# The state space tables of a two-block kernel: V and W as whole products with powers of a, K from a block diagonal operand, the small chain moved

### What does this kernel compute?

```python
def s5_mixer(u, lam_re, lam_im, log_step, b_re, b_im, c_re, c_im, d, glu_w, glu_b):
    lr = jnp.minimum(lam_re, -1e-4); li = lam_im
    step = jnp.exp(log_step)[:, None]
    mag = jnp.exp(lr * step); ang = li * step
    abr = mag * jnp.cos(ang); abi = mag * jnp.sin(ang)
    nr = abr - 1.0; ni = abi
    den = lr * lr + li * li
    cr = ((nr * lr + ni * li) / den)[..., None]
    ci = ((ni * lr - nr * li) / den)[..., None]
    bbr = cr * b_re - ci * b_im
    bbi = cr * b_im + ci * b_re
    bu_r = jnp.einsum('blgh,gph->blgp', u, bbr)
    bu_i = jnp.einsum('blgh,gph->blgp', u, bbi)
    _, _, sr, si = lax.associative_scan(_complex_affine_combine, (a_r, a_i, bu_r, bu_i), axis=1)
    y = (jnp.einsum('blgp,ghp->blgh', sr, c_re) - jnp.einsum('blgp,ghp->blgh', si, c_im) + d * u)
    ...
```

### Which lines change?

The small chain (step, mag, the two sines, Bbar's factors) is no longer run between the pieces of w_in but behind tiles 1, 2 and 3 of the token loop. GpSimd, after Tc and Ts, makes the powers 0 to 8 of a by doubling, then Bbar in place, then a zero-filled operand in which each pair's two groups stand block diagonally. B and C are loaded, and um8 is gathered, in the input stage's SyncE queue. In the table stage V and W are each made in two halves of the pairs, six operations a half on 1024 elements per partition; K comes from 32 matmuls with a 128x32 operand (before: 64 with 64x16), and is copied into M by 16 transfers on two queues (before: 8 on one). VectorE makes the bias row after V; before, it came first.

```diff
 input_projection
-        w_st = c.sb(st, "win_stage", [P, 2, D])
+        w_st = tab["stage"]
 ...sync
             for n in range(3, n_all):
                 fetch(n)
-            e.wait_ge(*um_st(1))
+                if n == 7:
+                    e.wait_ge(*um_st(1))
+                    for m in range(MCH):
+                        for s in range(CH):
+                            e.dma_start(tab["um8"][H * s:H * (s + 1), m, :], bass.AP(
+                                tensor=um_d.tensor, offset=(m * CH + s) * W5,
+                                ap=[[1, H], [H, G]])).then_inc(*um8_in.up())
+                if n == 14:
+                    e.wait_ge(*phased(1))
+                    for i, name in enumerate(("B_re", "B_im", "C_re", "C_im")):
+                        e.dma_start(tab["bc"][:, i, :, :], t[name]).then_inc(*bc_in.up())
+            e.wait_ge(*um8_in(MCH * CH))
 ...gpsimd, after Tc and Ts (the last of which ups phased)
+            put(e.memset, pr[:, :, 0], 1.0)
+            put(e.memset, pi[:, :, 0], 0.0)
+            put(e.tensor_copy, pr[:, :, 1], ar)
+            put(e.tensor_copy, pi[:, :, 1], ai)
+            for n in (1, 2, 4):
+                complex_product(tt, pr[:, :, n + 1:2 * n + 1], pi[:, :, n + 1:2 * n + 1],
+                                pr[:, :, 1:n + 1], pi[:, :, 1:n + 1], spread(pr[:, :, n], n),
+                                spread(pi[:, :, n], n), four)
+            e.wait_ge(*bc_in(4))
+            complex_product(tt, br, bi, spread(cr, H), spread(ci, H), br, bi, ...)
+            for z, b in ((zr, br), (zi, bi)):
+                put(e.memset, z[:, :, :], 0.0)
+                for side in range(2):
+                    rows = slice(PS * side, PS * (side + 1))
+                    put(e.tensor_copy, z[rows, :, H * side:H * (side + 1)], b[rows, :, :])
 ...scalar: Exp, Exp, Exp and Sin, Sin from k = 0, 1, 3, 5 of the loop over w_in's pieces to
+                if n == 1: (Exp for step)   if n == 2: (Exp, Exp, Sin)   if n == 3: (Sin)
 ...vector: the chain from k = 0, 3 and behind the loop to
+                if n == 1: (lr, t1, ang, angle_in_range(0.0))
+                if n == 2: (angle_in_range(math.pi / 2))
+                if n == 3: discretise()

 ssm_tables
+        def intra(e, side, landed):
+            for s in range(CH):
+                e.dma_start(Mp[H * s:H * (s + 1), :, side, H * s:P],
+                            K[H * side:H * (side + 1), :, 0:P - H * s]).then_inc(*landed.up())
 ...sync
-            (B, C, and um8's 16 transfers)
+            (d's two halves), rel
             e.wait_ge(*m_zero(1))
             e.wait_ge(*k_made(1))
-            for s in range(CH):
-                e.dma_start(tab["M"][H * s:H * (s + 1), :, H * s:P], K[0:H, :, 0:P - H * s])
-            e.wait_ge(*um8_in(MCH * CH))
+            intra(e, 0, m_in)
             e.wait_ge(*m_in(CH))
+            e.wait_ge(*m2_in(CH))
             e.wait_ge(*skew_st(1))
 ...gpsimd
+            (diag and dd = d on the diagonal, before the memset of M)
 ...scalar
+            e.activation(Vr[:, :, 0, :], bc[:, 2, :, :], ACT.Copy)
+            e.activation(Vi[:, :, 0, :], bc[:, 3, :, :], ACT.Copy, scale=-1.0)
-            (8 copies of K from PSUM, 16x512)
+            (4 copies of K from PSUM, 32x512)
+            e.wait_ge(*m_zero(1))
+            e.wait_ge(*k_made(1))
+            intra(e, 1, m2_in)
             (8 copies of E from PSUM)
 ...vector
-            (ext: the bias row) (Bbar) (V, W step by step, 128x256) (dd) (K += dd)
+            for half in range(2):
+                qs = slice(half * HQ, (half + 1) * HQ)
+                cr_, ci_ = by_shift(bc[:, 2], qs), by_shift(bc[:, 3], qs)
+                pr, pi = powers(0, qs, 1, 1), powers(1, qs, 1, 1)
+                tt(p1, cr_, pr, ALU.mult)
+                tt(p2, ci_, pi, ALU.mult)
+                tt(p3, cr_, pi, ALU.mult)
+                tt(p4, ci_, pr, ALU.mult)
+                tt(Vr[:, qs, 1:CH + 1, :], p1, p2, ALU.subtract)
+                made(e.scalar_tensor_tensor(Vi[:, qs, 1:CH + 1, :], p3, -1.0, p4, ALU.mult,
+                                            ALU.subtract), v_made)
             (ext: the bias row, 8x511 and 8x257)
+            for half in range(2):
+                complex_product(tt, W[0][:, qs], W[1][:, qs], by_shift(bc[:, 0], qs),
+                                by_shift(bc[:, 1], qs), powers(0, qs, CH - 1, -1),
+                                powers(1, qs, CH - 1, -1), (p1, p2, p3, p4), w_made)
+                if half == 0:
+                    e.wait_ge(*k_out(4))
+                    e.wait_ge(*d_made(2))
+                    tt(K[:, :, 0:H], K[:, :, 0:H], dd[:, :, :], ALU.add, k_made)
 ...tensor
-            e.wait_ge(*v_made(1))
-            (64 matmuls of K: bb[x][rows, q, :], 64x16, by side)
+            for n in range(4):
+                if n % 2 == 0:
+                    e.wait_ge(*v_made(n // 2 + 1))
+                for j in range(4):
+                    o, q = bank(4 + n)[0:2 * H, j * P:(j + 1) * P], 4 * n + j
+                    e.matmul(o, bbz[0][:, q, :], tab["Vr"][:, q, 0:P], start=True, stop=False)
+                    done = e.matmul(o, bbz[1][:, q, :], tab["Vi"][:, q, 0:P], start=False, stop=True)
+            (E's transposes: the first half of the pairs behind w_made(1), the second behind w_made(2))
```

More of the change, by code:

```diff
@@ L222, in input_projection @@
         xv = by_time(t["x"][0])
-        cols_in, = c.loads(1)
+        um_d = c.u_meta[:, :]
+        cols_in, bc_in, um8_in = c.loads(3)
         w_in, x_in = c.loads(2), c.loads(NX)
         um_st, = c.loads(1, "pool")
-        ident_made, pool_step = c.events("pool", 2)
+        ident_made, pool_step, phased = c.events("pool", 3)
         squared, w_high, x_high, root, u_out, stepped, mags, sines = c.events("act", 8)
@@ L271, in gpsimd, with made, tt @@
             before = small_made(1)
-            def made(ins):
+            def made(ins, done=pool_step):
                 nonlocal before
-                ins.then_inc(*pool_step.up())
-                before = pool_step(pool_step.n)
-            def tt(o, x, y, op):
+                ins.then_inc(*done.up())
+                before = done(done.n)
+            def tt(o, x, y, op, done=pool_step):
                 e.wait_ge(*before)
-                made(e.tensor_tensor(o, x, y, op))
+                made(e.tensor_tensor(o, x, y, op), done)
             def put(fn, *args):
@@ L308, in gpsimd @@
                                     Tc[:, :, lo:hi], Ts[:, :, lo:hi], spread(Tc[:, :, n], hi - lo),
-                                    spread(Ts[:, :, n], hi - lo), tmps(hi - lo))
+                                    spread(Ts[:, :, n], hi - lo), tmps(hi - lo),
+                                    phased if lo + TW >= m and 2 * n >= NCH else None)
                 n *= 2
+            pr, pi = tab["pw"][:, 0, :, :], tab["pw"][:, 1, :, :]
+            put(e.memset, pr[:, :, 0], 1.0)
+            put(e.memset, pi[:, :, 0], 0.0)
+            put(e.tensor_copy, pr[:, :, 1], ar)
+            put(e.tensor_copy, pi[:, :, 1], ai)
+            zr, zi = tab["bbz"]
+            for n in (1, 2, 4):
+                four = [z[:, :, 16 * i:16 * i + n] for z in (zr, zi) for i in range(2)]
+                complex_product(tt, pr[:, :, n + 1:2 * n + 1], pi[:, :, n + 1:2 * n + 1],
+                                pr[:, :, 1:n + 1], pi[:, :, 1:n + 1], spread(pr[:, :, n], n),
+                                spread(pi[:, :, n], n), four)
+            br, bi = tab["bc"][:, 0, :, :], tab["bc"][:, 1, :, :]
+            e.wait_ge(*bc_in(4))
+            complex_product(tt, br, bi, spread(cr, H), spread(ci, H), br, bi,
+                            [z[:, :, 16 * i:16 * i + 16] for z in (zr, zi) for i in range(2)])
+            for z, b in ((zr, br), (zi, bi)):
[3 more added lines that the diff above has]
+                    put(e.tensor_copy, z[rows, :, H * side:H * (side + 1)], b[rows, :, :])
         def scalar(e):
@@ L333, in scalar @@
                              scale=c.col("g1", k)).then_inc(*w_high.up())
[L334 to L340, removed]
                 if k == 2:
                     turn(0)
[L343 to L346, removed]
             for n in range(1, n_all + 1):
@@ L361, in scalar @@
                 e.activation(dst, src, ACT.Copy, scale=rs[:, m:m + 1]).then_inc(*u_out.up())
+                if n == 1:
+                    e.activation(step, c.col("log_step", 0, NQ), ACT.Exp).then_inc(*stepped.up())
+                if n == 2:
+                    e.wait_ge(*decay(1))
+                    e.activation(mag, t1, ACT.Exp).then_inc(*mags.up())
+                    e.activation(tab["rho"][:, :], t1, ACT.Exp, scale=float(CH)).then_inc(
+                        *mags.up())
+                if n in (2, 3):
+                    e.wait_ge(*angle(n - 1))
+                    e.activation((sn, c1)[n - 2], r1, ACT.Sin).then_inc(*sines.up())
         def vector(e):
@@ L430, in vector @@
```

(132 more changed lines are left out.)

### What did one profiled run look like?

The page is one execution under the profiler, slowest core; times in us unless marked ns, Lnnn a source line. Parts: engine busy times, 40 slices in busy tenths (PEclk is TensorE's granted clock), DMA queues, the critical chain, the costliest instruction groups (busy, mean ns, idle before and its releaser), DMA issues. The chain is left out here.

```text
span 3868.4 us, 42959 instructions
## 1 busy us (share of the span) xinstructions
PE 3517.6 (91%) x17428; PEld 2851.8 (74%) x17428; DVE 1724.5 (45%) x2584; ACT 1094.7 (28%) x1850; POOL 500.4 (13%) x594
## 2 busy tenths in 40 slices
PE   7967779899999997999999989999998699779997
PEld 6854458688888886788888867777676588668886
DVE  3253554444444447544444433232232377533333
ACT  3211343211111114111111133333243366522222
POOL 4203300000000002000000012101110265101111
PEclk9975989899999999999999999999999799889998
DMA  2110022511111123211111034342232344232120
GB/s 87 41 44 13 6 93 93 180 49 50 49 49 50 49 66 104 93 49 49 50 49 46 15 121 156 104 134 96 94 118 83 112 121 99 91 113 71 53 71 22
DMA packets 217043, 293.26 MB, mean 76 GB/s; under 512 B 28032, under 2 KB 157848, under 8 KB 214784
## 3 DMA queue, kind: packets, MB, share of 16 engines
q1 hardware_dynamic: 204352, 249.43, 21.5%
q0 software_dynamic: 10192, 32.71, 2.2%
q10 hardware_dynamic: 2304, 8.39, 0.5%
HBM read 226.20 MB, written 66.25 MB: 76 GB/s over the span
## 5 line engine op out<-in xcount | busy, mean ns | idle before, releaser
L120 PE MATMUL bank<-n_hi,gate_up_lo 128*128 128x512 f32 x1408 | 547.8, 389 | 0.2 <-DVE n_lo L143 0.2
L121 PE MATMUL bank<-n_lo,gate_up_hi 128*128 128x512 f32 x1408 | 547.7, 389 | 0.0
L122 PE MATMUL bank<-n_hi,gate_up_hi 128*128 128x512 f32 x1408 | 547.7, 389 | 0.0
L1373 DVE TENSOR_TENSOR ff_acc<-ff_acc,bank 128x1024 f32<-128x1024 f32 x352 | 418.0, 1218 | 27.7 <-PE bank L122 4.9
L1361 DVE TENSOR_TENSOR ff<-silu,bank 128x512 f32<-128x512 f32 x88 | 60.5, 687 | 625.4 <-PE bank L122 612.2
L120 PEld LDWEIGHTS bank<-n_hi,gate_up_lo 128*128 128x128 f32 x1408 | 264.3, 188 | 55.3 <-issue 0.4
L122 PEld LDWEIGHTS bank<-n_hi,gate_up_hi 128*128 128x128 f32 x1408 | 264.3, 188 | 54.9
L121 PEld LDWEIGHTS bank<-n_lo,gate_up_hi 128*128 128x128 f32 x1408 | 264.3, 188 | 54.7
L120 PE MATMUL bank<-down_hi,ff_lo 128*128 128x512 f32 x704 | 277.0, 393 | 17.0 <-DVE ff_acc L1373 8.5
L121 PE MATMUL bank<-down_lo,ff_hi 128*128 128x512 f32 x704 | 275.7, 392 | 0.0
L122 PE MATMUL bank<-down_hi,ff_hi 128*128 128x512 f32 x704 | 275.6, 392 | 0.0
(11 more groups left out here) (354 smaller groups left out, 7215.9 us busy)
## 6 DMA issues: line engine op xcount, KB each, us to landing
pw_stage<-in_w_in SPq DMA_DIRECT2D x56, 512.0 KB, 4.4
ff_stage<-in_w_gate SPq DMA_DIRECT2D x44, 512.0 KB
ff_stage<-in_w_up SPq DMA_DIRECT2D x44, 512.0 KB
ff_stage<-in_w_down SPq DMA_DIRECT2D x44, 512.0 KB, 3.5
x_ring<-in_x SPq DMA_DIRECT2D x16, 512.0 KB, 3.5
x_res<-in_x SPq DMA_DIRECT2D x16, 512.0 KB, 3.5
h<-x_res ACTq DMA_DIRECT2D x16, 512.0 KB, 2.6
z<-h SPq DMA_DIRECT2D x16, 512.0 KB, 4.3
```

Source lines behind the costliest of these rows:

```text
L120: e.matmul(out, lhs[1], rhs[0], start=first, stop=False)
L121: e.matmul(out, lhs[0], rhs[1], start=False, stop=False)
L122: return e.matmul(out, lhs[0], rhs[0], start=False, stop=last)
L1373: e.tensor_tensor(both, both, banks[pair][:, :, :], ALU.add).then_inc(*added.up())
```

### How fast was the old version?

| | before |
|---|---|
| median time (lowest to highest of 3 runs) | 3874.24 us (3870.86 to 3874.39) |
| the profiled execution: its time, its span | 3870.34 us, 3868.4 us |
| TensorE busy | 3517.6 us, 91% |
| VectorE busy | 1724.5 us, 45% |
| ScalarE busy | 1094.7 us, 28% |
| GpSimd busy | 500.4 us, 13% |
| granted TensorE clock, mean over the span | 0.947 |

### What was expected?

The prediction took the wait for tables between input stage and scan, 69.5 us, as all on the path; 3874.2 us minus 28 (table stage) minus 0.5 (small chain's move) gave 3845.7 us, range 3838 to 3856.

### What happened to the run time?

New time over old: 0.9898, so faster.

The changed kernel took 3831.02 us (median of 4 executions, 3822.41 to 3845.22), the kernel before 3872.59 us (median of 4, 3870.86 to 3874.39): a ratio of 0.9898, with a 95% interval of 0.9871 to 0.9924. The executions after lie 22.8 us apart, those of before 3.5 us. The profiled execution after is the fastest, 3822.41 us, with a span of 3820.7 us.

A forecast was written before the change was run, and what follows sets the result against it.

The forecast's parts named there:

- TensorE mostly waits for tables, and all of that time is on the path: Between table stage start (241.87 us) and first scan operation (311.35), TensorE has nothing else to do: 69.5 us, all on the path.
- V in halves at 249.6 and 257.3 from the length of a 1024-element operation: VectorE, table stage: 1283 ns per 1024-element operation, six per half (7.7 us); V ready at 249.6 and 257.3 instead of 273.20.
- The bias row at 2.5 us "by the old row": VectorE makes the bias row after V in 2.5 us, done at 259.8; half of W at 267.5, d added 0.4 us later.
- Sixteen half-size copies into M in 7 us, landing near 278; the skew copy (3 MB of bias rows, to HBM) last, at 282.4: End of table stage: copies into M about 7 us instead of 12.33; skew copy issued near 262.4, taking 20.0 us, lands last.
- The second half of W copied into E near 280: Table stage: the second half of W, transposed and copied, ends near 280 us, before the skew copy's expected landing near 282.4.
- "A load has almost two tiles of slack", so the loads moved into the input stage cost nothing; GpSimd's later start fits; 0.5 us from the chain's move: Input stage: meta copies (23.51 us of SyncE's queue) cost nothing; GpSimd starting some 35 us later fits; chain's move saves 0.5 us.
- The sum counts the table stage and the chain's move, and nothing for the scan: Whole kernel: 28 us saved in the table stage plus 0.5 us from the small chain's move; no term for the scan.

### Why was the prediction wrong?

The main cause of the gain is the table stage, on whose end everything waits: it lasts 45.0 us instead of 69.5, so the scan starts at 286.91 instead of 311.35 us, 24.4 us earlier. The other 17 us of the measured 41.6 come from no work that the change took away. They go with the moment at which TensorE's clock rises inside the scan, which differs between executions of the same kernel, and with which executions were drawn first: over all executions on record the medians are 3869.5 us before (36) and 3841.9 us after (12), 27.5 us apart. That is close to the forecast 28.5, but partly by luck, since the stage gave only 24.4. The forecast missed the eight executions that were compared because its sum held nothing for the scan and its range left no room for it.

- *TensorE mostly waits for tables, and all of that time is on the path*: right. With V and W alone put back to step by step the stage lasted 55.1 us; the whole products are worth 10.1 us, the earlier loads, the smaller K and the other moves 14.4 us.
- *V in halves at 249.6 and 257.3 from the length of a 1024-element operation*: right; the halves were done at 249.76 and 257.31, an operation taking 1.23 us.
- *The bias row at 2.5 us "by the old row"*: mis-sized. It took 0.7 us here (0.41 and 0.27); the old row's 2.21 us had run beside GpSimd's memset. So d had been added to K by 265.8, not 267.9.
- *Sixteen half-size copies into M in 7 us, landing near 278; the skew copy (3 MB of bias rows, to HBM) last, at 282.4*: wrong in the order. The copies took 12.6 us to issue and landed at 286.0, after the skew copy (281.4). The late bias row sends the skew copy out 5.5 us before them (260.42 and 265.90), and the two overlap. With the bias row made first, 12.3 us passed from the first issue to the last landing instead of 20.1, and the stage lasted 40.1 us, 4.9 us less. The forecast put both in the same 20 us and gave each its time alone. This term was mis-sized: 24.4 us instead of 28.
- *The second half of W copied into E near 280*: late. ScalarE first issued its eight copies into M, until 278.2, and finished E at 283.5. This cost nothing here; with the bias row first it was what ended the stage.
- *"A load has almost two tiles of slack", so the loads moved into the input stage cost nothing; GpSimd's later start fits; 0.5 us from the chain's move*: the first two held, the third did not show. The stage began at 241.9 us as before; the 16 meta copies took 9.02 us of SyncE's queue there, not 23.51. The weights were not ready noticeably sooner: VectorE's last low part began at 33.89 instead of 34.08 us.
- *The sum counts the table stage and the chain's move, and nothing for the scan*: this is the step that failed. The profile before showed the scan at half clock for 69 us, and the forecast took its length as fixed without giving a reason. In the profiled execution after it ran at half clock for 16 us only, and from the scan's start to the output projection passed 210.2 us instead of 231.2. The unaltered changed kernel, profiled again, had the clock low for 70 us and needed 231.1 us there; its 3847.62 us lie close to what the forecast's own sum, with 24.4 for 28.5, comes to (3874.2 - 24.4 = 3849.8). Over all executions the kernel before took 3847.48 to 3874.64 us (36) and the changed kernel 3821.36 to 3847.62 us (12): both ends lie 26 to 27 us lower. The first four executions of the kernel before, 3870.86 to 3874.39, had looked like a narrow spread and were all from the upper part.
- That most of the spread is the clock was shown by keeping TensorE busy with useless matmuls up to the scan and through its first three steps: the kernel before, its tables untouched, then ran the scan at 2.4 GHz and took 3848.10 us (3845.87 to 3853.53). Filling most of the idle ahead of the scan, and none inside it, made no difference that could be seen (3867.30 against 3868.43 us): the clock fell again near the scan's start and was low for some 58 us.

The Trainium skill, "TensorE: Matmul & The Clock Gate", section "Part 1: The HAM clock gate", says that the activity monitor runs free of the kernel's start, so that the point of the rise differs between runs of the same kernel, and that a ramp costs under 1% of a typical span. The traces agree that the point differs, and with the cost: 16 us and 70 us at the low clock in two executions of the changed kernel, 21 us apart to the output projection, in spans of 3820.7 and 3845.9 us. For back-to-back matmuls the section puts the variation of the rise at about half a microsecond. In this scan, whose matmuls pause in every step, it is over 50 us, and the measurement decides.

What stays open: why the rise comes after 16 us once and after 70 us another time with the same instructions, and whether the change shifts the odds between them: 8 of 36 executions before and 2 of 12 after lie within 7 us of their kernel's lowest, too few to tell. Not every execution was profiled, so the share of the clock in the 41.6 us between the medians is worked out by difference from the profiled ones. Nothing that was run fixes the moment except keeping the clock from falling.

### What carries over to other kernels?

When a latency-bound stage in front of a sparse one is shortened, read the granted clock of the following stage as well, and more than one execution of it: its rise can move the time by as much as the change does, and a narrow spread of a few executions doesn't show that it is fixed. A chain of products, each from the one before, becomes one wide product with a table of powers if an idle engine can make that table early. Before putting a small operation later, look at what it starts: here 0.7 us of VectorE work held back a 20 us copy, which then met the transfers that end the stage and cost 4.9 us.

### What did the runs show of the hardware that was not expected?

- TensorE stayed at 1.2 GHz for 68.7 us of the scan while its matmuls were busy 58.69 us of it, and rose to 2.4 GHz in the middle of equal steps.
- VectorE's operation on 8x511 elements took 2.21 us while GpSimd's memset of 128x4096 ran (241.87 to 245.38 us) and ended at 245.65, just behind it; it took 2.29 and 2.38 us in two more traces with the memset beside it, and 0.41 us in all five without. The Trainium skill, "SBUF — State Buffer", section "SBUF: two separate sides", says that VectorE in some modes and GpSimd share a pair of SBUF ports, and that whoever comes second waits for the whole operation; this row agrees with it.
- Sixteen gathers of 4-byte elements took SyncE 23.51 us beside the 3 MB skew copy, and 9.02 us in the input stage, without it.
- Sixteen copies into M on two queues needed 12.3 us from the first issue to the last landing alone, 20.1 us beside the skew copy, and 18.3 us where only its last 10 us overlapped; there the issue took 7.7 us, as it does alone, instead of 12.6.
